# Last stage inside the experts' block, three tiles summed as products with diagonals, first roots reordered

## The diff under test

The block of the last stage goes away. Each engine now runs its part of it (`final_sp`, `final_pool`, and so on) at the end of its own program in the experts' block; GpSimd adds to the semaphore `fin_all` once all scatters have landed, and SyncE waits for it before it loads the rows. The rows land in `mixT` and `w_gate_up_early` instead of a tile of their own; the gain's load stands before that wait. The sums of tiles 1, 3 and 5 are made by TensorE, as two products with diagonal matrices of the gates added up in a bank, and VectorE adds the bank to `x2` by halves of 512 columns. ScalarE takes a root of a constant before its first square of the last stage, and does so in the first stage too. There the root of tile 0 stands directly behind its square, ahead of the square of tile 1.

```diff
--- before.py
+++ after.py
...
             rs = self.sb(c, "x_rs", [P, NT])
+            one = self.sb(c, "x_one", [P, 2])
+            s_one = self.sem(c, "x_one_set")
...
+                act.wait_ge(s_one, 1)
+                act.activation(one[:, 1:2], one[:, 0:1], ACT.Sqrt)
                 for half in range(2):
                     for i in range(4 * half, 4 * half + 4):
                         square(i)
-                        if i % 4:
+                        if i == 0:
+                            root(0)
+                        if i % 4 and i > 1:
                             root(i - 1)
...
+                dve.memset(one[:, 0:1], 1.0).then_inc(s_one, 1)
...
+            final_sp, final_act, final_dve, final_pool, final_pe = self.final_parts(c)
             block = c.enter_context(nc.Block())
...
                 further(sp, body)
+                final_sp(sp)
...
                 further(pool, over, lambda: pool.wait_ge(O["lists"], 1), scattered)
+                final_pool(pool)
...
                 further(pe, over, over_lists)
+                final_pe(pe)
...
                 further(act, over)
+                final_act(act)
...
                 further(dve, over, over_lists)
+                final_dve(dve)
...
-    def final_stage(self):
...
+    def final_parts(self, c):
+        late = self.mixT[:].rearrange("p (a k) d -> p a k d", k=2)
+        early = self.gu_early[:].rearrange("p j a n -> p (j a n)").rearrange("p (a k d) -> p a k d", k=2, d=D)
+        y = [late[:, i, :, :] for i in range(4)] + [early[:, i, :, :] for i in range(4)]
+        gain = self.sb(c, "fin_gain", [P, D])
+        sq = self.sb(c, "fin_sq", [P, D])
+        ss = self.sb(c, "fin_ss", [P, NT])
+        root = self.sb(c, "fin_root", [P, 1])
+        x2 = self.x2
+        S = {n: self.sem(c, "fin_" + n) for n in ("all", "g", "diag", "both", "b", "ss", "ms", "rc", "rt", "o", "out")}
+        Y = [self.sem(c, f"fin_y{i}") for i in range(NT)]
+        yv = self.yd.rearrange("(i p k) d -> p i k d", p=P, k=2)
+        diag = self.sb(c, "fin_diag", [P, 3, 2, P])
+        by_pe = {1: 0, 3: 1, 5: 2}
+
+        def final_sp(sp):
+            sp.dma_start(gain[:], self.i["norm_final"].partition_broadcast(P)).then_inc(S["g"], 16)
+            sp.wait_ge(S["all"], 1)
+            for i in range(NT):
+                sp.dma_start(y[i], yv[:, i, :, :]).then_inc(Y[i], 16)
+            for i in range(NT):
+                sp.wait_ge(S["o"], i + 1)
+                sp.dma_start(self.out[i * P:(i + 1) * P, :], x2[:, i, :]).then_inc(S["out"], 16)
+            sp.wait_ge(S["out"], 16 * NT)
+
+        def final_pool(pool):
+            pool.sem_inc(S["all"], 1)
+
+        def final_pe(pe):
+            pe.wait_ge(S["diag"], 6)
+            for i, j in by_pe.items():
+                pe.wait_ge(Y[i], 16)
+                for half in range(2):
+                    for k in range(2):
+                        ins = pe.matmul(self.bank[2 * j + half][:], diag[:, j, k, :], y[i][:, k, half * HALF:(half + 1) * HALF],
+                                        start=k == 0, stop=k == 1)
+                    ins.then_inc(S["both"], 1)
+
+        def final_act(act):
+            act.activation(root[:], self.con("ones")[:, 0:1], ACT.Sqrt)
+            for i in range(NT):
+                act.wait_ge(S["b"], 2 * i + 2)
+                if i:
+                    act.wait_ge(S["ss"], i)
+                act.activation(sq[:], x2[:, i, :], ACT.Square, accum_out=ss[:, i:i + 1]).then_inc(S["ss"], 1)
+                act.wait_ge(S["rc"], i + 1)
+                act.activation(ss[:, i:i + 1], ss[:, i:i + 1], ACT.Sqrt).then_inc(S["rt"], 1)
+
+        def final_dve(dve):
+            for i, j in by_pe.items():
+                for k in range(2):
+                    dve.tensor_scalar(diag[:, j, k, :], self.con("ident"), self.gates12[:, k, i:i + 1], None, ALU.mult).then_inc(S["diag"], 1)
+
+            def summed(i):
+                if i in by_pe:
+                    for half in range(2):
+                        part = x2[:, i, half * HALF:(half + 1) * HALF]
+                        dve.wait_ge(S["both"], 2 * by_pe[i] + half + 1)
+                        dve.tensor_tensor(part, part, self.bank[2 * by_pe[i] + half][:], ALU.add).then_inc(S["b"], 1)
+                    return
+                dve.wait_ge(Y[i], 16)
+                dve.scalar_tensor_tensor(x2[:, i, :], y[i][:, 0, :], self.gates12[:, 0, i:i + 1], x2[:, i, :], ALU.mult, ALU.add).then_inc(S["b"], 1)
+                dve.wait_ge(S["b"], 2 * i + 1)
+                dve.scalar_tensor_tensor(x2[:, i, :], y[i][:, 1, :], self.gates12[:, 1, i:i + 1], x2[:, i, :], ALU.mult, ALU.add).then_inc(S["b"], 1)
+
+            summed(0)
+            dve.wait_ge(S["g"], 16)
+            for i in range(NT):
+                dve.wait_ge(S["ss"], i + 1)
+                dve.tensor_scalar(ss[:, i:i + 1], ss[:, i:i + 1], 1.0 / D, EPS, ALU.mult, ALU.add).then_inc(S["ms"], 1)
+                dve.wait_ge(S["ms"], i + 1)
+                dve.reciprocal(ss[:, i:i + 1], ss[:, i:i + 1]).then_inc(S["rc"], 1)
+                if i + 1 < NT:
+                    summed(i + 1)
+                dve.wait_ge(S["rt"], i + 1)
+                dve.scalar_tensor_tensor(x2[:, i, :], x2[:, i, :], ss[:, i:i + 1], gain[:], ALU.mult, ALU.mult).then_inc(S["o"], 1)
+
+        return final_sp, final_act, final_dve, final_pool, final_pe
...
                 self.run_stage(self.route_stage)
                 self.run_stage(self.expert_stage)
-            self.run_stage(self.final_stage)
```

## The program it belongs to

```python
def rms_norm(x, gain):
    y = x * rsqrt(mean(x * x, axis=-1) + 1e-6)
    return y * gain

h = rms_norm(x, norm_mix)
x = x + hybrid_mixer(h, ...)          # three groups of recurrent heads, then w_out
h = rms_norm(x, norm_ffn)
# each token goes to two experts; y1, y2 are their rows, g1, g2 its gates
x = x + g1 * y1 + g2 * y2
out = rms_norm(x, norm_final)
```

## Baseline

| what | value |
| --- | --- |
| time, median of 3 runs | 1342.14 us (1340.59 to 1342.97) |
| the profiled execution: own time, span | 1338.96 us, 1337.2 us |
| busy over the span: PE, DVE, ACT, POOL | 92%, 41%, 28%, 8% |
| first load of `fin_y` issued, last DVE instruction ended | 1294.02 us, 1333.62 us |
| `fin_y` loads, issue to landing, min / median / max | 4.8 / 13.3 / 20.3 us |
| last scatters of `expert_rows`, median issue to landing | 3.2 us |
| eight PE instructions of one expert's down product (four float32 products of 512 columns), clock at 1.00 | 3.60 us |
| granted clock of TensorE, 1286 to 1294, from 1294 on | 0.61, 0.50 |

### Its profile

How to read it: one execution, slowest core, us unless ns; L and a number is a source line. 1 busy time by engine, 2 the same in 40 slices (tenths; PEclk the granted TensorE clock), 3 DMA queues, 4 the chain that set the end, 5 groups by cost and what they waited for, 6 DMA issues and landing times. The chain is left out here.

```text
span 1337.2 us, 22628 instructions
## 1 busy us (share of the span) xinstructions
PE 1229.3 (92%) x9267; PEld 725.3 (54%) x9267; DVE 547.0 (41%) x1088; ACT 377.4 (28%) x687; POOL 110.5 (8%) x164
## 2 busy tenths in 40 slices
PE   6999999998999999999999999989999999999930
PEld 4444756565786485675856755554444444444410
DVE  3227654545210385756857545442111111111118
ACT  4274434343222441625316222111111111111112
POOL 0000000000000010100101000002212222222100
PEclk9999999999999999999999999999999999999975
DMA  6200100003000210101104043007999999899437
GB/s 224 69 0 3 33 18 2 2 2 113 2 1 1 80 34 16 32 18 32 34 25 195 3 148 125 32 26 243 329 326 332 326 320 315 308 323 315 181 110 300
DMA packets 114162, 167.07 MB, mean 125 GB/s; under 512 B 11286, under 2 KB 96796, under 8 KB 108828
## 3 DMA queue, kind: packets, MB, share of 16 engines
q1 hardware_dynamic: 104860, 149.01, 32.1%
q0 software_dynamic: 9216, 16.80, 3.4%
HBM read 157.37 MB, written 25.18 MB: 137 GB/s over the span
## 5 line engine op out<-in xcount | busy, mean ns | idle before, releaser
L751 PE MATMUL bank<-hT_or_x,w_three 128*128 128x512 f32 x384 | 177.8, 599 | 4.1 <-ACT gdn_raw L654 2.1
L2073 PE MATMUL bank<-w_gate_up_early,lru_w_or_z 128*128 128x512 f32 x256 | 112.6, 593 | 0.7 <-ACT lru_w_or_z L2143 0.7
L2073 PE MATMUL bank<-mixT,lru_w_or_z 128*128 128x512 f32 x256 | 112.5, 592 | 0.0
L751 PEld LDWEIGHTS bank<-hT_or_x,w_three 128*128 128x128 f32 x384 | 68.8, 192 | 70.0 <-issue 66.4
L2143 ACT ACTIVATE lru_w_or_z<-bank 128x512 f32<-128x512 f32 x32 | 19.1, 597 | 270.4 <-PE bank L2065 270.4
L2218 DVE COPY ex_hid_t<-bank 128x256 f32<-128x256 f32 x32 | 13.6, 425 | 187.1 <-PE bank L2078 187.1
L1098 PE MATMUL bank<-hT_or_x,w_three 128*128 128x512 f32 x192 | 89.9, 607 | 0.0
L2073 PEld LDWEIGHTS bank<-mixT,lru_w_or_z 128*128 128x128 f32 x256 | 48.6, 190 | 61.2 <-issue 61.2
L2073 PEld LDWEIGHTS bank<-w_gate_up_early,lru_w_or_z 128*128 128x128 f32 x256 | 48.5, 190 | 61.3 <-issue 61.3
L604 POOL TENSOR_TENSOR gdn_work<-gdn_work,cons_sb 128x512 f32<-128x512 f32 x8 | 12.8, 1622 | 637.6 <-ACT gdn_work L676 637.6
L1093 PE MATMUL bank<-arena 64*64 64x64 f32 x1280 | 57.6, 221 | 5.8 <-ACT arena L1397 5.0
(11 more groups left out here) (394 smaller groups left out, 1902.1 us busy)
## 6 DMA issues: line engine op xcount, KB each, us to landing
w_gate_up_early<-moe_w_gate SPq DMA_DIRECT2D x16, 1024.0 KB, 5.8
w_gate_up_early<-moe_w_up SPq DMA_DIRECT2D x16, 1024.0 KB, 10.2
w_down_early<-moe_w_down SPq DMA_DIRECT2D x16, 1024.0 KB, 12.1
mixT<-moe_w_gate SPq DMA_DIRECT2D x16, 1024.0 KB, 5.8
mixT<-moe_w_up SPq DMA_DIRECT2D x16, 1024.0 KB, 10.3
ex_w_down<-moe_w_down SPq DMA_DIRECT2D x16, 1024.0 KB, 12.2
w_three<-w_in SPq DMA_DIRECT2D x18, 512.0 KB, 3.9
fin_y<-expert_rows SPq DMA_DIRECT2D x8, 1024.0 KB, 13.3
```

The costliest lines, as they stand in the source:

```text
L751: ins = pe.matmul(self.bank[b0 + half][:], wqkv[:, m, kt, :], self.hT[:, kt, half * HALF:(half + 1) * HALF], start=kt == 0, stop=kt == KT - 1)
L2073: ins = pe.matmul(bank[gb][:], xt[:, b, kt, :], W[w][0][:, kt, :], start=kt == 0, stop=kt == KT - 1)
```

## Timing with the edit

Faster: a run takes 0.55% less time than it did.

The changed kernel takes 1334.57 us (median of 6 runs, 1327.75 to 1335.51) against 1342.56 us before (median of 6, 1339.72 to 1343.38). The ratio is 0.9945, with a 95% interval from 0.9929 to 0.9961: 7.4 us less, between 5.2 and 9.5; the two medians themselves are 8.0 us apart. The profiled execution took 1327.75 us with a span of 1325.9; it is the fastest of the six, so its whole difference to the profiled execution of before, 11.3 us, must not be taken for the effect of the change.

A forecast was written before the change was run, and what follows sets the result against it. The prediction took TensorE to bound the kernel's untouched body, with the change acting where TensorE is no bottleneck. Its terms, 4.5 - 0.4 + 1.0 = 5.1 us off, gave 1337 us, 8 times in 10 between 1333 and 1340.5.

The forecast's parts named there:

- The seam: Last scatter's issue to the last stage's first load: GpSimd signals SyncE directly instead of a block's end, 4.5 us less.
- The last stage: VectorE's chain there: tiles 3 and 5 save 2.4 us, tile 1 comes 2.5 to 2.8 us later, net 0.4 us longer.
- Tiles 3 and 5: Last stage: summing a tile on TensorE leaves VectorE 1.2 us less, so 2.4 us for these two.
- tile 1 loses: Last stage: eight product instructions behind an idle TensorE take 5.6 us plus 0.7 us add, 2.5 to 2.8 us later.
- The first stage: At the start, the Sqrt table load of 1.28 us moves into idle time before the first tile, 1.0 us less.
- The strongest way to no gain: Clearing the experts' semaphores behind the last store costs 4.5 us, half clock through tile 3 another 1.5 us: 1342.7 us.
- Its other half: Last stage: half clock kept on through tile 3 costs another 1.5 us.

## Afterwards

### Why the prediction was right, and where its terms were off

The kernel became 7.4 us faster by the ratio (0.9945, from 0.9929 to 0.9961). The main cause is that the last stage no longer waits for the end of a block, the clearing of its semaphores and a barrier: from the issue of the last scatter to the first load of rows it takes 4.84 us instead of 9.67. With the last stage put back into a block of its own and the gain's load back behind tile 0's rows, and everything else of the change kept, it was 9.68 us again, and the kernel took 1341.55 us, 1.0003 times the kernel before. Not all of that loss is the block: in that trace the last stage was also 3.23 us longer than in the changed kernel, as tile 1's products started 2.10 us later and took 1.14 us more. The forecast was 1337 us, 5.1 us off, and the measured 1334.57 lies within its range of 1333 to 1340.5. It had the direction and the main place right, and one of its three terms wrong.

The seam. Forecast: 4.5 us less; measured 4.83. That they are so close is luck, for three errors cancelled. The signal from GpSimd to SyncE was allowed 1.5 us, a guess that no row stood behind, and took 0.29 us from the landing to the load's issue. The scatter was taken to land 3.2 us after its issue and took 4.55 us, because the gain's 0.5 MB load was now issued 0.55 us before it; the forecast put that effect at nothing. With that load moved to the start of the experts' block, the scatter landed after 3.2 us and scatter to load was 3.49 us. And the time from the landing to the old stage's first load was rounded to 6 us, where the forecast's own rows give 6.47 (1294.02 - 1284.35 - 3.2).

The last stage. Forecast: 0.4 us longer; measured 1.44 us shorter. This is the step that failed, and it failed at tile 1. The forecast had tile 1 summed 2.5 to 2.8 us later than before, counted from the first load of rows, and used the 2.8; it was 1.20 us (13.25 against 12.05). It had its direction right. Of the 1.6 us between 2.8 and 1.20, 0.9 are the landing of tile 1's rows. The forecast moved it 1.2 us forward for the gain's load taken out from between the loads of tiles 0 and 1, and the products could start 7.34 us after the first load, where they started 9.44 us after it with the old block and the gain behind tile 0, 2.10 us apart. Of these, about 0.5 us come from the issue, as SyncE no longer issues the gain's load first; what makes the rest more than 1.2 us was not tried. The eight product instructions took 5.22 us to the last add rather than 5.6, another 0.4, and the rest is that 2.8 was used where the forecast's own numbers give 2.5. Tiles 3 and 5 shortened VectorE's round, the time from one tile's last multiplication to the next one's, from 4.07 to 2.75 us each, 1.32 less and not 1.2, since two adds of a half take 1.27 us in a row and not twice 0.69.

That tile 1 loses was right: with tiles 3 and 5 alone on TensorE the last stage took 36.83 us, against 38.16 with all three and 39.06 with none. So 0.54 of the 1.44 us came without any sum on TensorE: with its rows landing earlier, VectorE itself had tile 1 summed 11.51 us after the first load instead of 12.05. That half clock is the reason was right too: with ten products of no use ahead of it, so that its own ran at full clock, the stage took 36.65 us. How much half clock takes differs from run to run: in the profiled run of the changed kernel about half of tile 1's products ran at it, and in the run with the old block nearly all (6.36 us instead of 5.22).

The first stage. Forecast: 1.0 us less, as the third tile might land late; measured 1.42 us in the profiled pair, and 0.7 to 1.8 us over the seven traces with the new order (first product of the projection at 14.85 to 15.98, against 16.66 in the one trace of before). The forecast said that the table load stood between the first root and the third square. It stood ahead of the first root, at 8.83, and held up both, so the step comes out the same. The third tile did land late: its square waited for the rows in the changed kernel. The stages behind keep that time: the next stage's first product starts at 47.4 us against 48.8, and later ones at 346.9 against 348.4 and at 422.3 against 423.8.

The strongest way to no gain, the semaphores' clearing moved behind the last store, cost 0.23 us: from the end of the last multiplication to the span's end 3.81 us instead of 3.58. It was 3.81 to 3.91 us in the six traces without the last block, and 3.51 and 3.58 in the two with it. Its other half, half clock kept on through tile 3, did not cost anything in the changed kernel: tile 3's products ran at full clock, with 1.00 granted.

The terms as measured, 4.83 + 1.44 + 1.42 - 0.23, give 7.46 us. The rest of the 11.3 us between the two profiled spans, 3.84 us, lies in the stages that the change leaves alone. Some 3.4 us of it are falls of the granted clock that the trace of before has and that of the changed kernel has not, so they are no effect of the change; the other 0.4 us were not traced to a place.

What is not settled: the traces give the three sums on TensorE together 0.90 us, one trace each, with 0.27 us between the last stages of two kernels that have the same instructions there. The timed runs neither show nor refute it (the kernel with all sums on VectorE had 0.9919, from 0.9893 to 0.9944, and the changed one 0.9945, from 0.9929 to 0.9961). Which part of the block's end takes the time, the clearing, the barrier or the new block's first instructions, was not tried, and neither was the order of the roots apart from the early table load.

### What to carry to other kernels

Where two stages meet on a single wait, read the time from the landing of the last transfer to the issue of the next one: here some 6 us of it were the block's end, and a semaphore between two engines did the same in 0.3 us. TensorE, idle for 13.75 us, began tile 1's products at half clock and so cost VectorE 1.3 us, while it saved 1.1 us at each of the tiles that were needed later. So where TensorE has been idle, give it what is needed late, or keep it at work until then; the products that keep it at work must end before the rows land, which ten did and fourteen did not. A load that is moved out of one gap lands in another: look at what else is under way where it goes.

### What the runs showed of the hardware that was not expected

A 0.5 MB load issued 0.55 us ahead of an indirect scatter of 0.23 MB made the scatter land 4.55 us after its issue instead of some 3.2 us; without it, the next load's issue came 1.35 us sooner. Five kernels with that load had 4.5 to 4.8 us, and three without it 3.2. How long TensorE stayed at half clock when it started again was not fixed: in three kernels with the same eight product instructions for tile 1 behind an idle stretch, 5.22, 5.37 and 6.36 us passed from the first to the last half's add.
